# Opening of an eight-core encoder step: the conditioning's shift loaded behind eight FFN tiles that run without it

## The chip, the cores and the metric

The kernel runs on the 8 cores of one Trainium2 chip. Each core computes one prompt stream and two sample streams with all weights; nothing is exchanged between the cores. The metric is the device time of the slowest core, in microseconds (us). An engine is called by its name in the profile: PE is the matrix engine (PEld its weight load), DVE the vector engine, ACT the scalar engine, POOL the general one, SP the queue that issues transfers. A number after L is a line of the kernel before.

## The reference, cut to what matters

One layer: a gated FFN, attention beside a short convolution, and a second gated FFN. The opening computes the conditioning and the first half of the first FFN:

```
mod = silu(c) @ w_ada + b_ada                  # 9 vectors of 1024: shift, scale, gate, three times
h = rmsnorm(x, g_ffn1) * (1 + scale1) + shift1 # every channel, every token
a, b = split(h @ w_ffn1_in)                    # 1024 -> 2 x 2816
(silu(a) * b) @ w_ffn1_out
```

The shift is a vector over channels, so `h @ w` is `(rmsnorm * (1 + scale)) @ w` plus the vector `shift @ w`.

## The kernel before, in words

**Layout.** Activations lie transposed, channels on partitions. The 2176 tokens of a core are five blocks `tb`: four of 512 (one prompt) and one of 128 (two samples). `RX` holds x in fp32, `H` the modulated input in bf16, 8 channel groups `i` of 128 each. The hidden width of 2816 is 22 tiles `j`; one weight tile `w1i j` holds the a and the b half of one j, 1 MB of fp32 in memory that the transfer casts to 512 KB of bf16 in one of 8 slots of `wsall`. An FFN tile (j, tb) is 16 matmuls of 512 columns (8 for a, 8 for b), a silu on ACT (L1429) and a product on DVE (L1589), which leaves the gate in `gv`.

**Order.** `make_plan` writes one list of steps, and each engine walks the list and takes its own steps in order; every engine waits on semaphores and never passes a waiting step. Transfers are issued by two queues: SP has c, x (2 MB a block, `in_x`) and small constants, POOL has the conditioning weights `ada_in` (eight tiles of 1 MB in memory: kind 1 is the scale, kind 0 the shift, four quarters q each) and the FFN weights through the ring (`ring.pump`).

**The opening.** POOL issues scale and shift of quarters 0 and 1, w1i 0 and 1, scale and shift of quarters 2 and 3, then w1i 2; then it waits for x of block 1 (end of the step `consts`) before it issues w1i 3 to 7. SP issues x of block 0 and the constants at once, x of block 1 when the last conditioning tile is in, x of block 2 when w1i 4 is in, and each further block behind the one ahead. The squares of block 0 (ACT, L1382), eight matmuls with ones (L1154) and Ln and Exp on ACT (L1397, L1400) give 1/rms in a PSUM bank. `ada_slice` (PE L1167, DVE L1530 and L1533) computes scale and shift of one quarter, `mod` multiplies x by scale and 1/rms on DVE (L1568, into one of two fp32 buffers `TW`), and ACT adds the shift and writes `H` (L1407). The eight steps `first` (PE L1191) run tiles j = 0 and 1 of block 0 side by side, one channel group at a time as H comes; `first_out` ends them. From then on the order is: block 0 with j = 2 to 6, then blocks 1 to 4 with j = 0 to 6, then j = 7 to 21 over all blocks. `ahead` puts squares, statistics and mods of block tb + 1 between the tiles of block tb. `csum` is a running sum over cached log-gates that DVE, POOL and SP do on the side.

## Time and profile before

| | |
|---|---|
| median of 3 runs | 1837.71 us (1836.91 to 2069.82) |
| profiled execution, span of the slowest core (core 4) | 1836.1 us |
| spans of all cores | 1829.9 to 1836.1 us |
| PE busy in that span | 1768.1 us (96%), 13200 matmuls |
| DVE, ACT, POOL busy | 730.7, 770.9, 346.7 us |
| chain that ended last | PE 92%, DMA 4%, POOL 2%, DVE 1% |

The span runs from the first to the last instruction of one profiled execution on its slowest core; the median is that of separate runs and is 1.6 us longer than this span. The page cuts the span into 40 slices of 45.9 us: PE is busy three tenths of the first and seven tenths of the second, and nine or more of nearly all others.

### The profile page before, as it was taken

How to read it: one execution, taken by the hardware profiler on the slowest of the kernel's cores; microseconds unless marked ns; L12 is line 12 of the kernel's file. 1: busy time of each engine (PE TensorE's matmuls, PEld its weight loads, DVE VectorE, ACT ScalarE, POOL GpSimd, SP SyncE). 2: the span in 40 equal slices, each digit the busy share in tenths (PEclk: the TensorE clock that was granted, in tenths of full speed). 3: DMA queues.
4: the chain of work that ended last, by engine and by line, in shares of the span. 5: the costliest groups of instructions: out<-in, count | busy, mean ns of one | idle time of the engine just before them, and what ended most of it. 6: DMA issues, size and time to landing. Idle time of an engine off the chain costs nothing.

```text
span 1836.1 us, 36381 instructions; the slowest of 8 cores (1829.9 to 1836.1 us)
## 1 busy us (share of the span) xinstructions
PE 1768.1 (96%) x13200; PEld 947.5 (52%) x13200; DVE 730.7 (40%) x1401; ACT 770.9 (42%) x1501; POOL 346.7 (19%) x574
## 2 busy tenths in 40 slices
PE   3799999999998899999999999999999999999997
PEld 1345545555454465656565656665445444544444
DVE  1343233122266445454545445454742223312255
ACT  2563100111266566666666666665751110011134
POOL 2012000111246322111111112112610000000044
PEclk8999999999999999999999999999999999999999
DMA  9803602896227332313133322333223210412113
GB/s 176 203 10 57 108 6 39 136 168 102 70 104 149 72 86 37 85 37 86 36 86 53 89 61 64 70 119 63 100 47 58 35 30 1 81 35 35 18 61 135
DMA packets 42845, 138.01 MB, mean 75 GB/s; under 512 B 5763, under 2 KB 8171, under 8 KB 39827
## 3 DMA queue, kind: packets, MB, share of 16 engines
q0 software_dynamic: 25328, 80.99, 27.0%
q1 hardware_dynamic: 17343, 54.69, 8.4%
q8 instruction: 111, 1.82, 0.4%
q14 instruction: 63, 0.52, 0.1%
HBM read 180.18 MB, written 36.22 MB: 118 GB/s over the span
## 4 chain that ended last, share of the span: by engine, by line
PE 92%; DMA 4%; POOL 2%; DVE 1%; issue 1%; ACT 0%; DVEq 0%; SPq 0%; POOLq 0%; ACTq 0%
PE pb L1204 34%; PE pb L1237 21%; PE pb L1226 21%; PE pb L1289 6%; PE pb L1303 4%; PE pb L1250 3%; DMA RG<-w_ada 2%; DMA wsall<-w1i 1%; PE pb L1285 1%; PE pb L1180 1%; DMA RX<-xT 1%; POOL RX L1851 0%; PE pb L1358 0%; PE pb L1325 0%; PE pb L1343 0%
## 5 line engine op out<-in xcount | busy, mean ns | idle before, releaser
L1204 PE MATMUL pb<-H,wsall 128*128 128x512 bf16 (+1 forms) x3488 | 645.2, 347 | 8.6 <-DMA wsall<-w1i 6.0
L1237 PE MATMUL pb<-H,wsall 128*128 128x512 bf16 (+1 forms) x2240 | 494.4, 347 | 6.6 <-ACT RX L1452 4.0
L1204 PEld LDWEIGHTS pb<-H,wsall 128*128 128x128 bf16 x3488 | 311.9, 98 | 339.7 <-issue 14.0
L1502 ACT ACTIVATE RG<-pb 128x512 bf16<-128x512 f32 (+3 forms) x688 | 349.0, 530 | 185.6 <-PE pb L1289 137.8
L1226 PE MATMUL pb<-RG,wsall 128*128 128x512 bf16 (+1 forms) x2080 | 387.7, 348 | 1.7 <-DVE RX L1619 1.0
L1429 ACT ACTIVATE tw<-pb 128x512 bf16<-128x512 f32 (+1 forms) x218 | 115.5, 531 | 601.4 <-PE pb L1204 596.0
L1589 DVE TENSOR_TENSOR RG<-pb,tw 128x512 bf16<-128x512 f32 (+1 forms) x218 | 132.7, 611 | 475.5 <-PE pb L1204 422.2
L1226 PEld LDWEIGHTS pb<-RG,wsall 128*128 128x128 bf16 x2080 | 186.5, 98 | 199.7 <-issue 4.9
L1237 PEld LDWEIGHTS pb<-H,wsall 128*128 128x128 bf16 x2240 | 198.0, 97 | 157.5 <-issue 12.4
L1303 PEld LDWEIGHTS pb<-RX,RG 128*128 128x128 bf16 x2176 | 140.3, 98 | 103.2 <-issue 2.3
L1289 PE MATMUL pb<-RX 68*128 68x512 bf16 (+1 forms) x570 | 189.2, 346 | 3.6 <-DMA RX<-fd 3.6
L1619 DVE SCALAR_TENSOR_TENSOR RX<-pb,DER,RX 128x512 f32<-128x512 f32 (+1 forms) x192 | 110.8, 593 | 175.0 <-PE pb L1226 170.6
L1303 PE MATMUL pb<-RX,RG 128*128 128x65 bf16 x2176 | 170.5, 193 | 1.5 <-POOL RG L1969 1.5
L1969 POOL TENSOR_SCALAR_AFFINE_SELECT RG<-RG 128x128 bf16<-128x128 bf16 x248 | 88.8, 360 | 410.8 <-ACT RG L1502 407.8
L1913 POOL TENSOR_TENSOR scr<-scr 128x512 f32<-128x512 f32 (+1 forms) x84 | 97.3, 1159 | 131.9 <-ACT scr L1389 129.9
L1389 ACT ACTIVATE scr<-RX 128x512 f32<-128x512 f32 (+1 forms) x112 | 64.6, 584 | 101.5 <-DVE RX L1619 95.4
L1407 ACT ACTIVATE H<-tw,MOD 128x512 bf16<-128x512 f32 (+1 forms) x144 | 80.0, 594 | 55.8 <-DVE tw L1568 55.3
L1568 DVE SCALAR_TENSOR_TENSOR tw<-RX,DER,pb 128x512 f32<-128x512 f32 (+1 forms) x144 | 78.8, 586 | 13.8 <-ACT pb L1400 7.9
L1250 PE MATMUL pb<-wsall,H 128*128 128x128 bf16 x1088 | 71.8, 219 | 0.3 <-DVE RG L1802 0.3
L1250 PEld LDWEIGHTS pb<-wsall,H 128*128 128x128 bf16 x1088 | 65.8, 98 | 7.0 <-issue 0.9
L1289 PEld LDWEIGHTS pb<-RX 68*128 68x128 bf16 x570 | 55.3, 98 | 8.9 <-issue 4.0
L1705 DVE SCALAR_TENSOR_TENSOR tw<-RG,CWH,tw 128x512 f32<-128x512 f32 (+1 forms) x80 | 53.9, 674 | 8.8
(141 smaller groups left out, 969.3 us busy)
## 6 DMA issues: line engine op xcount, KB each, us to landing
wsall<-w_in POOLq DMA_DIRECT2D x32, 512.0 KB, 6.6
wsall<-w_ada POOLq DMA_DIRECT2D x28, 512.0 KB, 12.5
wsall<-w1i POOLq DMA_DIRECT2D x22, 512.0 KB, 13.5
wsall<-w2i POOLq DMA_DIRECT2D x22, 512.0 KB, 8.4
RX<-xT SPq DMA_DIRECT2D x4, 2048.0 KB, 11.4
xs<-RX SPq DMA_DIRECT2D x4, 2048.0 KB, 7.4
kT<-RX SPq DMA_DIRECT2D x32, 256.0 KB, 3.2
vo<-RX SPq DMA_DIRECT2D x32, 256.0 KB, 2.3
```

What stands on the lines that cost most here:

```text
L1204: ins = mm(PB[b][:, 0:n], lhsT=v[:, a, i, :], rhs=H[:, i, t0:t0 + n], start=i == 0, stop=i == 7)
L1226: ins = mm(PB[b][:, 0:n], lhsT=WS[slot_of[tiles[q // 2]]][:, o:o + 128], rhs=src[:, q, t0:t0 + n], start=q == 0, stop=q == nk - 1)
L1237: ins = mm(PB[b][:, 0:n], lhsT=v[:, t["half"], i, :], rhs=H[:, i, t0:t0 + n], start=i == 0, stop=i == 7)
L1250: ins = mm(PB[b][:, qi * 128:(qi + 1) * 128], lhsT=H[:, i, ti * 128:(ti + 1) * 128], rhs=v[:, 1, i, :], start=i == 0, stop=i == 7)
L1289: ins = mm(PB[b][:, lo:512], lhsT=k_aug[st][0:68, hh, i * 128:(i + 1) * 128], rhs=q_aug[st][0:68, hh, q0 + lo:q0 + 512], start=True, stop= ...
L1303: ins = mm(ov[:, j, 0:65], lhsT=PT[t["pt"]][:, j * 128:(j + 1) * 128], rhs=v_ext[c % 2][:, i, hh, 0:65], start=t["first"] and j == t["js"][0],
L1429: actv(out=SAB[n_ % 2][:, 0:n], in_=PB[t["ba"]][:, 0:n], func=AF.Silu).then_inc(*act_done.mark(("silu", n_)))
L1502: actv(out=PT[t["pt"]][:, lo:hi], in_=PB[t["bank"]][:, lo:hi], func=AF.Exp).then_inc(*act_done.mark(("exp", t["n"])))
L1589: v.tensor_tensor(out=gv[:, j % 11, t0:t0 + n], in0=PB[t["bb"]][:, 0:n], in1=SAB[n_ % 2][:, 0:n], op=ALU.mult).then_inc(*dve_done.mark(("g ...
L1619: ins = v.scalar_tensor_tensor(out=x_[:, lo:lo + ln_], in0=PB[b][:, lo:lo + ln_], scalar=mod_ap(5, mo, seq_) if ph == 2 else der_ap(3 if p ...
L1913: end(g.tensor_tensor(out=o[:, 0:n], in0=SQF[0][:, 0:n], in1=SQF[t["s"]][:, 0:n], op=ALU.add), ("add", p, tb, i))
L1969: end(g.affine_select(out=pt, in_=pt, pattern=[[1, 128]], compare_op=ALU.is_ge, fill=0.0, base=0, channel_multiplier=-1), ("mask", t["n"]))
```

## The change

The shift's four tiles are issued behind the scale's four tiles, w1i 0 to 3 and x of block 1. A step `bare` multiplies x by scale and 1/rms on DVE and writes `H` directly, without shift. Eight FFN tiles (j = 0 to 3 for blocks 0 and 1) run on that H (`first` and `bare_mm`). Their sums are copied raw in fp32 from PSUM, a by ACT and b by DVE (`bare_out`), into the still empty places of x of block 3 (tiles 0 to 3) and H of blocks 2 and 3 (tiles 4 to 7). When the shift is there, 64 matmuls of 3 columns (`bias`) give shift times weights for j = 0 to 3, H of blocks 0 and 1 is written again with shift (`mod`), tiles j = 4 to 6 of both blocks follow in the usual way, and between them `bare_gate` does silu(a + bias) on ACT and (b + bias) times it on DVE from the copies. Squares, statistics and mods of block 2 stand at the end of this part. Block 2 and later go as before; x of block 3 is issued after gates 0 to 3, and the four `csum` steps start in block 2.

```diff
     add("in_c")
     for q in range(4):
-        add("ada_in", q=q)
-        if q == 1:
-            ring.pump(2)
+        add("ada_in", kind=1, q=q)
+        if q in (0, 1):
+            ring.pump(q + 1)
     add("in_x", tb=0)
     add("in_const")
-    ring.pump(3)
     add("in_x", tb=1)
     add("consts")
+    ring.pump(4)
+    for q in range(4):
+        add("ada_in", kind=0, q=q)
     ring.pump()
     for tb in (2, 3, 4):
         add("in_x", tb=tb)
     add("csb")
 
+    def ada_slice(kind, q, bank):
+        add("ada_slice", kind=kind, q=q, bank=bank, free=list(emptied[bank]))
+        emptied[bank] = [("dve", ("ada_slice", kind, q))]
+
+    def first_mm(q):
+        for k in (2 * q, 2 * q + 1):
+            add("first", i=k)
+
+    def bare_mods(tb, lo, hi):
+        for i in range(lo, hi):
+            add("bare", tb=tb, i=i, bank=nbank[tb])
+
+    def bare_tile(j, tb, steps=False):
+        n = cnt["ffn"]
+        cnt["ffn"] += 1
+        ba, bb = n % 2, 2 + n % 2
+        gates[("w1i", j, tb)] = n
+        bare_of[n] = (j, tb)
+        if n > 1:
+            add("bare_mm", n=n, j=j, tb=tb, ba=ba, bb=bb, steps=steps, free_a=list(emptied[ba]),
+                free_b=list(emptied[bb]))
+        emptied[ba] = [("act", ("bare_a", n))]
+        emptied[bb] = [("dve", ("bare_b", n))]
+        return lambda: add("bare_out", n=n, ba=ba, bb=bb, pe=("first", 7) if n < 2 else ("ffb", n))
+
+    def bare_gates(lo, hi):
+        for n in range(lo, hi):
+            add("bare_gate", n=n, j=bare_of[n][0], tb=bare_of[n][1])
+
+    bare_of = {}
     cnt["stat"] = 3
     for i in range(8):
         n_sq(0, 0, i)
     n_stats(0, 0)
     cnt["stat"] = 1
-
-    def ada_slice(q):
-        bank = (4, 5, 6, 4)[q]
-        add("ada_slice", q=q, bank=bank, free=list(emptied[bank]))
-        emptied[bank] = [("dve", ("ada_slice", q))]
-
-    def first_mm(q):
-        for k in (2 * q, 2 * q + 1):
-            add("first", i=k)
-
-    ada_slice(0)
-    n_mod(0, 0, 0)
-    n_mod(0, 0, 1)
+    ada_slice(1, 0, 4)
+    bare_mods(0, 0, 2)
     for q in range(1, 4):
-        ada_slice(q)
+        ada_slice(1, q, (4, 5, 6, 4)[q])
         first_mm(q - 1)
-        n_mod(0, 0, 2 * q)
-        n_mod(0, 0, 2 * q + 1)
+        bare_mods(0, 2 * q, 2 * q + 2)
     first_mm(3)
-    add("first_out")
-    for j in range(2):
-        gates[("w1i", j, 0)] = j
-        emptied[j] = [("act", ("silu", j))]
-        emptied[2 + j] = [("dve", ("gate", j))]
-    cnt["ffn"] = 2
+    out0, out1 = bare_tile(0, 0), bare_tile(1, 0)
+    out0()
+    out1()
     add("ones")
+    bare_tile(2, 0)()
+    for i in range(8):
+        n_sq(0, 1, i, "dve" if i % 2 == 1 else "act")
+    bare_tile(3, 0)()
+    n_stats(0, 1, on_vec=True)
+    bare_mods(1, 0, 8)
+    bare_tile(0, 1, steps=True)()
+    bare_tile(1, 1)()
+    ada_slice(0, 0, 4)
+    ada_slice(0, 1, 6)
+    for i in range(4):
+        n_mod(0, 0, i)
+    bare_tile(2, 1)()
+    ada_slice(0, 2, 4)
+    ada_slice(0, 3, 6)
+    for i in range(4, 8):
+        n_mod(0, 0, i)
+    add("shift")
+    bare_tile(3, 1)()
+    add("bias", bank=4, free=list(emptied[4]))
+    emptied[4] = [("dve", "bias")]
     many = lambda what, lo, hi: [(what, k) for k in range(lo, hi)]
-    pre = [[[], [], many("sq", 0, 8), [], many("mod", 0, 2), many("mod", 2, 5), many("mod", 5, 8), []],
-           [many("sq", 0, 4), many("sq", 4, 8), [], many("mod", 0, 3), many("mod", 3, 6), many("mod", 6, 8), [], []]]
+    pre = [many("sq", 0, 4), many("sq", 4, 8), [], many("mod", 0, 3), many("mod", 3, 6), many("mod", 6, 8), [], []]
 
     def ahead(tb, j):
-        for what, i in pre[tb > 0][j]:
+        for what, i in pre[j]:
             if what == "sq":
-                n_sq(0, tb + 1, i, "dve" if tb == 0 and i % 2 == 1 else "act")
+                n_sq(0, tb + 1, i)
             else:
                 n_mod(0, tb + 1, i)
 
     add("lfc_in", s=0, hf=0)
     add("lfc_in", s=0, hf=1)
+    for i in range(4):
+        n_mod(0, 1, i)
+    ffn_in("w1i", 4, 0)
+    for i in range(4, 8):
+        n_mod(0, 1, i)
+    ffn_in("w1i", 5, 0)
+    bare_gates(4, 6)
+    ffn_in("w1i", 4, 1)
+    bare_gates(6, 8)
+    ffn_in("w1i", 5, 1)
+    bare_gates(0, 2)
+    ffn_in("w1i", 6, 0)
+    bare_gates(2, 4)
+    for i in range(8):
+        n_sq(0, 2, i, "dve" if i % 2 == 1 else "act")
+    ffn_in("w1i", 6, 1)
+    n_stats(0, 2, on_vec=True)
+    for i in range(8):
+        n_mod(0, 2, i)
     sums = [(0, 0), (0, 1), (1, 0), (1, 1)]
-    for tb in range(5):
+    done_sums = 0
+    for tb in range(2, 5):
         for j in range(JB1):
             if tb < 4:
                 ahead(tb, j)
-            if tb > 0 or j > 1:
-                ffn_in("w1i", j, tb)
-            if tb < 4 and j == (2, 1)[tb > 0]:
-                n_stats(0, tb + 1, on_vec=tb == 0)
+            ffn_in("w1i", j, tb)
+            if tb < 4 and j == 1:
+                n_stats(0, tb + 1)
             if tb < 4 and j == JB1 - 1:
                 ahead(tb, JB1)
-            if tb > 0 and j == 0:
-                add("csum", s=sums[tb - 1][0], hf=sums[tb - 1][1])
-                if tb < 3:
-                    add("lfc_in", s=1, hf=tb - 1)
+            if j == 0 or (tb, j) == (2, 3):
+                s, hf = sums[done_sums]
+                done_sums += 1
+                add("csum", s=s, hf=hf)
+                if s == 0:
+                    add("lfc_in", s=1, hf=hf)
...
+        SHB = SCR[:, 4096:4120]
+        BIAS = CVO[:, 0:24]
+
+        def bare_buf(n, a):
+            if n < 4:
+                o = XOFF[3] + (2 * n + a) * 512
+                return RX[:, o:o + 512]
+            return H[:, 2 * (n - 4) + a, 1024:2048].bitcast(F32)
...
+                elif k == "bias":
+                    b = t["bank"]
+                    pe.wait_ge(dve_done, "shift")
+                    bank_free(t)
+                    for j in range(4):
+                        v = wtile(("w1i", j))
+                        for a in range(2):
+                            o = (j * 2 + a) * 3
                             for i in range(8):
-                                ins = mm(PB[b][:, o:o + 3], lhsT=v[:, j2, i, :], rhs=CSB[:, i * 3:i * 3 + 3],
+                                ins = mm(PB[b][:, o:o + 3], lhsT=v[:, a, i, :], rhs=SHB[:, i * 3:i * 3 + 3],
                                          start=i == 0, stop=i == 7)
-                    ins.then_inc(*pe_done.mark(("ada_slice", q)))
+                    ins.then_inc(*pe_done.mark("bias"))
+                elif k == "bare_mm":
+                    j, tb, n_ = t["j"], t["tb"], t["n"]
+                    t0, n = TBS[tb]
+                    weights_ready(("w1i", j))
+                    for free in (t["free_a"], t["free_b"]):
+                        for who, key in free:
+                            pe.wait_ge(done[who], key)
+                    v = wtile(("w1i", j))
+                    if not t["steps"]:
+                        pe.wait_ge(dve_done, ("bare", tb, 7))
+                    order = [(a, i) for i in range(8) for a in range(2)] if t["steps"] else [
+                        (a, i) for a in range(2) for i in range(8)]
+                    for a, i in order:
+                        if t["steps"]:
+                            pe.wait_ge(dve_done, ("bare", tb, i))
+                        ins = mm(PB[t["bb"] if a else t["ba"]][:, 0:n], lhsT=v[:, a, i, :], rhs=H[:, i, t0:t0 + n],
+                                 start=i == 0, stop=i == 7)
+                    ins.then_inc(*pe_done.mark(("ffb", n_)))
...
-                    pe.wait_ge(act_done, ("mod", 0, 0, i))
+                    pe.wait_ge(dve_done, ("bare", 0, i))
...
+                    if p == 0 and tb < 2:
+                        act.wait_ge(pe_done, ("ffb", 4 * tb + 3))
+                    if p == 0 and tb in (2, 3):
+                        act.wait_ge(dve_done, ("gate", 7))
...
+                elif k == "bare_out":
+                    n_ = t["n"]
+                    act.wait_ge(pe_done, t["pe"])
+                    if n_ > 3:
+                        act.wait_ge(dve_done, ("bare", 1, 7))
+                    actv(out=bare_buf(n_, 0), in_=PB[t["ba"]][:, 0:512], func=AF.Copy).then_inc(
+                        *act_done.mark(("bare_a", n_)))
+                elif k == "bare_gate":
+                    n_, j = t["n"], t["j"]
+                    act.wait_ge(dve_done, "bias")
+                    act.wait_ge(act_done, ("bare_a", n_))
+                    actv(out=bare_buf(n_, 0), in_=bare_buf(n_, 0), func=AF.Silu,
+                         bias=BIAS[:, j * 6:j * 6 + 1]).then_inc(*act_done.mark(("silu", n_)))
...
+                    if t["name"] == "w2i" or n_ > 9:
+                        act.wait_ge(dve_done, ("gate", n_ - 2))
...
+                elif k == "bare":
+                    tb, i, b = t["tb"], t["i"], t["bank"]
+                    t0 = TBS[tb][0]
+                    dve.wait_ge(act_done, ("rstd", 0, tb))
+                    own(("ada_slice", 1, i // 2))
                     v.scalar_tensor_tensor(
+                        out=H[:, i, t0:t0 + 512], in0=xt(i, tb), scalar=der_ap(0, i, 0), in1=PB[b][:, 0:512],
+                        op0=ALU.mult, op1=ALU.mult).then_inc(*dve_done.mark(("bare", tb, i)))
...
+                elif k == "bare_out":
+                    n_ = t["n"]
+                    dve.wait_ge(pe_done, t["pe"])
+                    v.tensor_copy(out=bare_buf(n_, 1), in_=PB[t["bb"]][:, 0:512]).then_inc(
+                        *dve_done.mark(("bare_b", n_)))
+                elif k == "shift":
+                    own(("ada_slice", 0, 3))
+                    dve.wait_ge(pe_done, ("stat", 0, 1))
+                    v.tensor_copy(out=SHB, in_=MOD[:, 0:24]).then_inc(*dve_done.mark("shift"))
+                elif k == "bias":
+                    dve.wait_ge(pe_done, "bias")
+                    v.tensor_copy(out=BIAS, in_=PB[t["bank"]][:, 0:24]).then_inc(*dve_done.mark("bias"))
+                elif k == "bare_gate":
+                    n_, j, tb = t["n"], t["j"], t["tb"]
+                    t0 = TBS[tb][0]
+                    dve.wait_ge(act_done, ("silu", n_))
+                    own("bias")
+                    own(("bare_b", n_))
+                    v.scalar_tensor_tensor(
+                        out=gv[:, j, t0:t0 + 512], in0=bare_buf(n_, 1), scalar=BIAS[:, j * 6 + 3:j * 6 + 4],
+                        in1=bare_buf(n_, 0), op0=ALU.add, op1=ALU.mult).then_inc(*dve_done.mark(("gate", n_)))
...
+                    kind, q = t["kind"], t["q"]
+                    if (kind, q) == (0, 0):
+                        pool.wait_ge(x_in[1], 0)
+                    i = kind * 4 + q
+                    g.dma_start(out=ada_early(kind, q), in_=w_ada[i * 128:(i + 1) * 128, :]).then_inc(
+                        *ada_in[kind][q].mark(0))
...
                 elif k == "in_x":
                     tb = t["tb"]
                     if tb == 1:
-                        sp.wait_ge(ada_in[3], 0)
+                        sp.wait_ge(ada_in[1][3], 0)
                     elif tb == 2:
-                        sp.wait_ge(slot_in[4], ("w1i", 4))
+                        sp.wait_ge(slot_in[5], ("w1i", 5))
                     elif tb > 2:
                         sp.wait_ge(x_in[tb - 1], 0)
+                    if tb == 3:
+                        sp.wait_ge(act_done, ("silu", 3))
+                        sp.wait_ge(dve_done, ("gate", 3))
```

## Rows read from the trace of the kernel before

**Rows 1.** The chain that ended last, to 140 us: start, duration, what.

```profile
6.47 38.10 DMA RG<-w_ada
44.65 10.52 DMA RX<-xT
57.26 20.45 DMA wsall<-w1i
78.11 10.52 PE pb L1204 x48
90.35 24.28 PE pb L1204 x112
114.63 1.73 PE pb L1154 x8
```

**Rows 2.** Busy by stretch, PE: stretch, length, busy, count, granted clock, DMA share, GB/s.

```profile
30.00:40.00 10.00, 5.11 (x42) 0.50 1.05 173
40.00:50.00 10.00, 7.68 (x53) 0.73 1.02 196
...
60.00:70.00 10.00, 7.53 (x28) 0.83 1.04 150
70.00:80.00 10.00, 6.54 (x31) 1.00 0.99 283
```

**Rows 3.** Transfers of single issues at 3.9, 44.6, 55.7 and 66.3 us: last number issue to landing.

```profile
wsall<-w1i POOLq DMA_DIRECT2D x1, 512.0 KB, 25.9
...
RX<-xT SPq DMA_DIRECT2D x1, 2048.0 KB, 10.5
...
wsall<-w1i POOLq DMA_DIRECT2D x1, 512.0 KB, 6.6
...
RX<-xT SPq DMA_DIRECT2D x1, 2048.0 KB, 14.1
```

**Rows 4.** Timeline, 20 to 54 us: start, duration, engine, line, operation, [idle before].

```profile
21.62 0.95 PE L1167 MATMUL pb<-CSB,RG 128*128 128x3 bf16 x32
21.87 1.28 ACT L1397 ACT_TABLE_LOAD   x1 [3.62 <-PE pb L1154]
23.16 0.60 ACT L1397 ACTIVATE tw<-pb 128x512 f32<-128x512 f32 x1
...
28.60 0.24 DVE L1530 TENSOR_TENSOR MOD<-pb,BADA 128x6 f32<-128x6 f32 x2 [28.60 <-DMA BFt<-b_f]
...
32.65 3.57 PE L1191 MATMUL pb<-H,wsall 128*128 128x512 bf16 x8 [5.37 <-ACT H L1407]
...
38.47 0.99 PE L1167 MATMUL pb<-CSB,RG 128*128 128x3 bf16 x32 [2.25 <-DMA RG<-w_ada]
39.32 3.18 PE L1191 MATMUL pb<-H,wsall 128*128 128x512 bf16 x8
...
45.64 5.15 PE L1191 MATMUL pb<-H,wsall 128*128 128x512 bf16 x16
```

**Rows 5.** Timeline, 55 to 75 us: squares, statistics, loads of tables, mods.

```profile
55.26 2.50 DVE L1522 TENSOR_TENSOR scr<-RX 128x512 bf16<-128x512 f32 x4 [0.53 <-DMA RX<-xT]
...
58.01 1.89 PE L1154 MATMUL pb<-scr,ones_bf 128*128 128x512 bf16 x8 [1.48 <-ACT tw L1429]
...
61.95 0.60 ACT L1400 ACTIVATE pb<-tw 128x512 f32<-128x512 f32 x1
...
62.47 12.18 PE L1204 MATMUL pb<-H,wsall 128*128 128x512 bf16 x48 [2.58 <-DMA wsall<-w1i]
...
66.45 1.28 ACT L1429 ACT_TABLE_LOAD   x1 [3.89 <-PE pb L1204]
...
72.46 1.40 DVE L1568 SCALAR_TENSOR_TENSOR tw<-RX,DER,pb 128x512 f32<-128x512 f32 x2
73.29 1.38 ACT L1407 ACTIVATE H<-tw,MOD 128x512 bf16<-128x512 f32 x2 [1.54 <-DVE tw L1568]
74.11 0.75 DVE L1568 SCALAR_TENSOR_TENSOR tw<-RX,DER,pb 128x512 f32<-128x512 f32 x1 [0.26 <-ACT H L1407]
```

**Rows 6.** Groups of one shape, whole span: busy, mean ns, idle before.

```profile
L1714 DVE TENSOR_TENSOR tw<-pb,tw 128x512 f32<-128x512 f32 x32 | 22.1, 690 | 2.4
...
L1701 DVE TENSOR_SCALAR tw<-RG,CWH 128x512 f32<-128x512 f32 x32 | 15.6, 487 | 3.4
...
L1731 DVE SCALAR_TENSOR_TENSOR RG<-tw 128x512 bf16<-128x512 f32 x22 | 15.2, 693 | 29.4 <-ACT tw L1479 16.5 <-ACT tw L1472 12.2 <-ACT RG L1502 0.6
L1442 ACT ACTIVATE RX<-pb 128x512 f32<-128x512 f32 x64 | 37.9, 596 | 20.4 <-PE pb L1303 14.6 <-PE pb L1285 4.2 <-PE pb L1289 1.5
```

**Rows 7.** Busy by stretch: PE, weight load, DVE, ACT, POOL, clock, DMA, GB/s.

```profile
50.00:60.00 10.00, 6.29 (x28) 2.37 (x26) 4.99 (x9) 5.07 (x9) 2.65 (x5) 1.00 0.53 147
```

**Rows 8.** The chain that ended last on core 6, where it reaches block 3's statistics.

```profile
115.86 1.73 PE pb L1154 x8
```

**Rows 9.** Span and mean granted clock of two cores.

```profile
core 4: 1836.1 us, clock 0.988
...
core 6: 1831.5 us, clock 0.990
```

60 lines of the change are left out of this document (23 added, 37 removed).

## The prediction

> **What bounds the kernel now.** I read the chain of waits first, then the opening's timeline on PE, then the times of single transfers. The chain goes through PE alone from 78.11 us on, with 92% of the whole span on PE; ahead of that it is made of transfers: 38.10 us on conditioning tiles, 10.52 on x of block 1, 20.45 on w1i 3 to 6 [rows 1]. So what counts is when PE starts the first tile of block 2, (0,2): all that follows it is the same in both kernels, and by then both have done the 14 tiles j = 0 to 6 of blocks 0 and 1. A tile costs PE 10.52 / 3 = 3.51 us after a pause and 24.28 / 7 = 3.47 in a run. Statistics of block 3 start at 114.63 behind (1,2), and tile (0,2) therefore starts at 90.35 + 5 x 3.47 = 107.7 us [rows 1]. Between 30 and 80 us PE was busy little more than half to three quarters of the time, partly at the lower of its two clocks [rows 2]. 32 full-width matmuls of `first` took 3.57 + 3.18 + 5.15 us in pieces [rows 4]; 48 took 12.18 us where the clock was low at the restart and 10.52 where it was not [rows 1, 5]: a restart at 1.2 GHz costs 1.66 us.
>
> **Part one: an earlier first stretch.** `first` needed the first ten tiles of POOL's queue (eight of conditioning, two of weights) and now needs six. The fifth landed at 3.87 + 25.9 = 29.8 [rows 3] and the tenth at 44.6 [rows 1], 2.96 us a tile, so the sixth is there at 32.8. x of block 1, which SP issues behind it, moves by four tiles, from 44.65 to 32.8. The first multiplier does not come earlier: DVE waits to 28.60 for the last small constant, BFt [rows 4], which keeps its place in SP's queue. The first bare product then ends at 29.8 (0.24 and 0.17 us of small work and 0.70 for half of a pair of 1.40 [rows 4, 5]; the ACT pass of 0.7 is gone), and PE starts there, not at 32.65. `first` is 32 matmuls: eight at the low clock 3.57, eight at 3.18, sixteen at 3.45, and two slices of 16 small matmuls, half of 0.99 each: it ends at 41.0, not 50.8. This is a gain of 9.8 us at that point.
>
> **Part two: the bare tiles.** After `first` PE waits for the two copies from PSUM (DVE 0.69, ACT 0.60 [rows 6]; a plain copy of DVE from PSUM has no row; 0.49, the pass over SBUF alone, is its lower end) and a hand-over, 0.9; tiles (2,0) and (3,0) end at 48.8. x of block 1 took 10.52 us beside one weight tile [rows 3]; it is now beside two, so 32.8 + 10.5 + 3.0 = 46.3. Squares, four on each of DVE and ACT, take 2.50 [rows 5], to 48.8, and with a hand-over of 0.2 and 1.73 for statistics [rows 1] it is 50.8. Ln and Exp, 0.60 each and small gaps, need no load of a table now as no silu stands between: 52.1. Eight bare products at 0.70 are the pace of tile (0,1), since PE needs less for a pair of matmuls: 58.3. Then tile 61.8, two slices 62.75, tile 66.2, two slices 67.15, tile 70.6. The shift's tiles do not hold this up: issued at 46.9, the first lands 6.6 later [rows 3] and the fourth some 10 after that, 63.5, and the last slices want it at 66.2. All four go to POOL's queue ahead of w1i 4 to 7, with the same bytes in all, so the last of them end when they did; w1i 5, two tiles behind the shift, is in at 69.5, and x of block 2, issued then, takes 14.1 us beside weights [rows 3]: 83.6, wanted at 94. On ACT and DVE this part adds 16 products in bare form and 16 copies; where PE waits for none, they cost nothing, as both engines are busy for 5 of the 10 us from 50 to 60 [rows 7].
>
> The 16 mods of blocks 0 and 1 must be done as well. DVE does two in 1.40 and starts the third 1.65 us after the first, because ACT has to empty the buffer [rows 5]: four take 3.1 on DVE and 0.8 more on ACT. Those of block 0, groups 4 to 7, start at 67.6 and end at 70.7; shift copy 0.1, then the bias matmuls: 64 at 0.99 / 32, 2.0 us [rows 4], on PE with nothing beside them. PE starts (4,0) at 72.9.
>
> **Part three: two new waits.** The first: mods 0 to 3 of block 1 run under (4,0); then gate (4,0) stands in DVE's queue ahead of mods 4 to 7. It waits for the silu, which stands behind ACT's mods (77.0) and needs a load of a table, 1.28 [rows 5], and 0.60: 78.9. DVE is free at 79.7, the last mods need 3.9 more: H of block 1 is complete at 83.6. PE has finished (5,0) at 79.8 and waits 3.8 us for it. The bare gates behind it (0.69 each on DVE [rows 6], 0.6 on ACT) fit beside tiles of 3.45. Four tiles: 97.4.
>
> The second: squares of block 2 stand on DVE behind gate (6,0) and two bare gates. The tile (6,0) ends at 93.95 and its gate at 94.75; 94.75 + 1.4 + 2.5 = 98.65, so PE waits 1.5 us and does statistics to 100.6. Load of a table, Ln, Exp: 2.65 us (as from 59.90 to 62.55 before [rows 5]). Then eight mods with nothing between: three periods of 1.65, 1.40, and 0.8 on ACT, 7.2 us. **H of block 2 is complete at 110.5, and PE stands for 10 us.** In the kernel before these steps are spread under tiles of the block ahead and cost PE nothing.
>
> **The sum.** (0,2) starts at 110.6 in place of 107.7: +2.9. The restart after 10 us of idle is at the low clock, +1.7; after the 3.8 us it may be or not, half of 1.7: +0.8. Together +5.4, so a span of 1836.1 + 5.4 = 1841.5, and with the 1.6 by which the median stands above this span, 1843. x of block 3 is issued behind gate (3,0) at 96.2 and lands near 105, its squares start on ACT after 110: hidden, by 5 us or more; `csum` likewise. If that cover were gone, DVE's queue would hold the gates of block 2.
>
> By the page "ScalarE: Activation LUTs" of the Trainium skill, section "What ACT_TABLE_LOAD costs", a switch is followed by a drain and costs about 2.66 us in all. This speaks against the change, which has two switches on its critical path; it would add 2.8 us, giving 1846. This trace disagrees: Ln starts at 23.16, right at the end of a load of 1.28 from 21.87 [rows 4], and I keep 1.28.
>
> **Bounds.** Bare product: 0.60 to 0.75, on the path 8 times, -0.8 to +0.4. x of block 1 lands 1 earlier (both queues share) to 3 later (POOL's two tiles first, and x alone slow): -0.2 to +3. Low clock in `first` to its end: 32 at 0.446 = 14.3, +4 there, of which +2 gets through. Restarts: -2.5 to +2. Slowest of eight cores: core 6 reached the statistics of block 3 at 115.86 [rows 8], later than core 4, but ended 4.6 us earlier [rows 9]; another draw of later pauses gives -3 to +1. I take the middle values where rows name them.
>
> **Rivals.**
> 1. *The clock stays low (slower).* PE starts earlier but in pieces: the wait for copies, for statistics, the step-wise tile (0,1). Before, it stayed at 0.50 from 30 to 40 us, and 0.73 from 40 to 50, under such a pattern [rows 2]. If it stays so until tile (3,0), that tile ends at 59 and not 48.8, with 10 us passed on: 1853. Decides: the granted clock between 40 and 50 us, low or full. Against: from 39.32 and 45.64 on, PE ran near the full rate soon after dense work set in. The page "TensorE: Matmul & The Clock Gate" of the Trainium skill, section "HAM oscillation — how this bites in real kernels", says that gaps in PE's work drop the clock again and each is paid anew; the restart at 62.47 agrees. Chance 0.13.
> 2. *The gain is kept (faster).* If PE reaches the first gated tile (4,0) by 66 and not 72.9 (x of block 1 shares evenly, mods hide, no pause at 79.8) and DVE has slack to bring squares early, the second wait starts some 8 us earlier: (0,2) at 102, 1830 to 1833. For: DVE and ACT are about half idle there. Against: both queues are in order, and 14 tiles plus 10 us of pure wait leave little. Chance 0.17.
> 3. *The transfers do not move.* x of block 1 lands at 50 or later, as w1i 2 and 3 go first: up to +4, 1847. Against: one weight tile more costs about 3 us, not 8 [rows 3]. Chance 0.10.
>
> The forecast as summed, 1838 to 1847, has 0.60. The range 1832 to 1851 takes in rival 3, most of rival 2 and the edge of rival 1. Two per cent is 37 us, about what a measurement of this kernel can tell from no change; no case reaches it but a pile of failures: faster 0.01, within 0.97, slower 0.02.
>
> **What would show it.** Right: `first` ends near 41; (4,0) starts near 73; PE idles 3 to 4 us ahead of (4,1) with ACT's mod as releaser; and about 10 us ahead of (0,2), near 110; the chain of waits leaves the transfers early and goes through DVE and ACT. Wrong: x of block 1 later than 48; a low clock after 45; PE waiting for a transfer after 50; or (0,2) before 105.

## The result, and the profile after

Over 17 runs of each, the changed kernel takes 1846.95 us (median) and the kernel before 1837.71: a ratio of 1.0056, 95% interval 1.004 to 1.0072. That is 9.2 us slower. The forecast was 1843, 5.4 slower: sign and range held, the size was 3.8 us short. Some runs, of the kernel before as well, have the clock of a die's four cores low for long and take 60 to 340 us more, and the ratios leave them out. The profiled execution spans 1844.6 us on core 0, its slowest core. In rows of another kernel than the one before, a number after L is a line of that kernel.

The opening went as laid out. The timeline of PE in the kernel after, core 0 (start, duration, engine, line, operation, [idle before <- releaser]), answers to [rows 4, 5] and to the first part of [rows 1]:

```profile
30.35 3.57 PE L1286 MATMUL pb<-H,wsall 128*128 128x512 bf16 x8 [7.09 <-DVE H L1650]
...
37.07 3.61 PE L1286 MATMUL pb<-H,wsall 128*128 128x512 bf16 x16
41.63 7.07 PE L1262 MATMUL pb<-H,wsall 128*128 128x512 bf16 x32 [0.94 <-DVE RX L1656]
48.70 1.89 PE L1221 MATMUL pb<-scr,ones_bf 128*128 128x512 bf16 x8
52.97 8.66 PE L1262 MATMUL pb<-H,wsall 128*128 128x512 bf16 x32 [2.38 <-DVE H L1650]
...
70.33 1.75 PE L1244 MATMUL pb<-scr,wsall 128*128 128x3 bf16 x64 [0.18 <-DVE scr L1661]
71.95 7.07 PE L1299 MATMUL pb<-H,wsall 128*128 128x512 bf16 x32
82.83 15.66 PE L1299 MATMUL pb<-H,wsall 128*128 128x512 bf16 x64 [3.81 <-ACT H L1506]
99.89 1.89 PE L1221 MATMUL pb<-scr,ones_bf 128*128 128x512 bf16 x8 [1.40 <-DVE scr L1630]
111.90 9.90 PE L1299 MATMUL pb<-H,wsall 128*128 128x512 bf16 x32 [10.13 <-ACT H L1506]
121.64 1.89 PE L1221 MATMUL pb<-scr,ones_bf 128*128 128x512 bf16 x8
123.36 13.98 PE L1299 MATMUL pb<-H,wsall 128*128 128x512 bf16 x64
138.51 10.52 PE L1299 MATMUL pb<-H,wsall 128*128 128x512 bf16 x48 [1.17 <-ACT tw L1537]
148.86 0.61 PE L1221 MATMUL pb<-scr,ones_bf 128*128 128x128 bf16 x8
```

Read it from the right: the brackets. `first` ends at 40.7 and not 50.8, and up to 79 us PE has no pause but 0.94, 2.38 and 0.18 us. Then come four pauses, of 3.81, 1.40, 10.13 and 1.17 us, none of which the kernel before has behind 82 us. Two of them are followed by slow matmuls: 64 in 15.66 us where 64 take 13.98 further down, and 32 in 9.90 where 32 take 7.07 (+2.8). The last row is the one to keep in mind: the statistics of block 4. The kernel before reaches them at 140.37 us on its slowest core, and from there on both slowest cores need 1695.7 us to the end of their spans. So the whole difference between these two cores, 8.5 us, has arisen by then. Other cores need other times for the rest: 1689.9 to 1695.7 before and 1692.2 to 1696.6 after, with the same work. The mean of the eight spans differs by 10.9 us, of which 8.8 have arisen by then. So a gain of one or two microseconds at that row need not be seen in the time, which is that of the slowest core. Below, "marker" is the start of these statistics, as the mean of the eight cores: 139.5 us before (136.95 to 141.59), 148.3 after (147.8 to 148.9).

Windows of core 0 after (stretch, length, busy and count of PE, PEld, DVE, ACT, POOL, granted clock, DMA share, GB/s) answer to [rows 2, 7]:

```profile
30.00:40.00 10.00, 9.65 (x62) 4.32 (x63) 5.99 (x14) 0.00 (x0) 0.00 (x0) 0.71 1.05 228
40.00:50.00 10.00, 9.05 (x43) 3.78 (x41) 5.59 (x10) 4.36 (x8) 4.24 (x8) 1.00 0.69 175
...
80.00:90.00 10.00, 7.17 (x26) 3.00 (x27) 5.40 (x9) 5.92 (x10) 0.00 (x0) 0.83 0.00 0
90.00:100.00 10.00, 8.61 (x41) 3.76 (x40) 7.12 (x12) 6.19 (x11) 0.00 (x0) 1.00 0.09 26
100.00:110.00 10.00, 1.77 (x8) 0.58 (x6) 4.92 (x8) 6.53 (x9) 0.00 (x0) 0.70 0.72 241
```

Between 30 and 50 us PE is busy 18.7 us where it was 12.8 before. The clock is full from 40 to 50, so rival 1 is out. The DMA share is near zero from 80 to 100, so no transfer has any part in the first two new pauses; from 100 to 110 x of block 3 is on its way, but the chain below has no transfer in the third.

What has is seen in the 60 longest pieces of the chain of waits of core 0 after (start, duration, what), of which four stretches stand here:

```profile
73.97 0.76 DVE tw L1705
75.51 0.70 issue
76.21 1.28 ACT L1537
78.20 0.69 DVE RG L1721
78.89 0.67 DVE tw L1705
79.64 0.73 ACT H L1506
80.47 0.76 DVE tw L1705
81.97 0.73 ACT H L1506
82.83 10.49 PE pb L1299 x40
...
101.85 1.28 ACT L1492
104.54 0.76 DVE tw L1705
105.38 0.73 ACT H L1506
...
111.04 0.73 ACT H L1506
111.90 9.90 PE pb L1299 x32
...
133.23 1.27 DVE RG L1731
```

In [rows 1] the chain was DMA and then PE alone. Now it goes from ACT to DVE and back: the load of silu's table (L1537, 1.28) and gate (4,0) ahead of the last mods of block 1; then the load for Ln (L1492) and eight mods for block 2 with PE idle; and at 133.23 the second column sum (L1731), the cause of the last pause.

### The profile page after: what moved, and what is told of

The parts are those of the page before. It is cut to its first block, busy times and chain, and to the rows that moved or that the text cites. A ratio compares the mean times of both kernels' runs of the same rounds, so it can differ in the third digit from the quotient of the medians.

```text
span 1844.6 us, 36576 instructions; the slowest of 8 cores (1840.4 to 1844.6 us)
## 1 busy us (share of the span) xinstructions
PE 1771.9 (96%) x13264; PEld 949.3 (51%) x13264; DVE 750.3 (41%) x1431; ACT 770.5 (42%) x1503; POOL 345.5 (19%) x574
## 4 chain that ended last, share of the span: by engine, by line
PE 92%; DVE 2%; ACT 2%; DMA 2%; issue 1%; SPq 0%; POOL 0%; DVEq 0%; ACTq 0%; POOLq 0%
PE pb L1299 32%; PE pb L1332 22%; PE pb L1321 21%; PE pb L1384 6%; PE pb L1398 4%; PE pb L1345 3%; DMA BFt<-b_f 1%; PE pb L1262 1%; PE pb L1380 1%; DVE tw L1705 1%; ACT H L1506 1%; PE pb L1275 1%; PE pb L1286 1%; PE pb L1453 0%; PE pb L1420 0%
## 5 line engine op out<-in xcount | busy, mean ns | idle before, releaser
L1299 PE MATMUL pb<-H,wsall 128*128 128x512 bf16 (+1 forms) x3392 | 627.0, 347 | 15.3 <-ACT H L1506 13.9
L1332 PE MATMUL pb<-H,wsall 128*128 128x512 bf16 (+1 forms) x2240 | 494.3, 347 | 6.6 <-ACT RX L1560 4.0
L1299 PEld LDWEIGHTS pb<-H,wsall 128*128 128x128 bf16 x3392 | 303.2, 98 | 336.7 <-issue 23.1
L1537 ACT ACTIVATE tw<-pb 128x512 bf16<-128x512 f32 (+1 forms) x212 | 111.9, 529 | 604.6 <-PE pb L1299 597.4
L1721 DVE TENSOR_TENSOR RG<-pb,tw 128x512 bf16<-128x512 f32 (+1 forms) x212 | 128.8, 609 | 468.6 <-PE pb L1299 422.5
L1332 PEld LDWEIGHTS pb<-H,wsall 128*128 128x128 bf16 x2240 | 198.0, 97 | 157.5 <-issue 12.3
## 6 DMA issues: line engine op xcount, KB each, us to landing
wsall<-w_ada POOLq DMA_DIRECT2D x28, 512.0 KB, 12.8
RX<-xT SPq DMA_DIRECT2D x4, 2048.0 KB, 12.1
```

What stands on the lines that cost most here:

```text
L1299: ins = mm(PB[b][:, 0:n], lhsT=v[:, a, i, :], rhs=H[:, i, t0:t0 + n], start=i == 0, stop=i == 7)
L1332: ins = mm(PB[b][:, 0:n], lhsT=v[:, t["half"], i, :], rhs=H[:, i, t0:t0 + n], start=i == 0, stop=i == 7)
L1537: actv(out=SAB[n_ % 2][:, 0:n], in_=PB[t["ba"]][:, 0:n], func=AF.Silu).then_inc(*act_done.mark(("silu", n_)))
L1721: v.tensor_tensor(out=gv[:, j % 11, t0:t0 + n], in0=PB[t["bb"]][:, 0:n], in1=SAB[n_ % 2][:, 0:n], op=ALU.mult).then_inc(*dve_done.mark(("g ...
```

## The experiments

All times are medians, all ratios are to the kernel before on the same chip; the kernel before took 1838.8, 1838.5 and 1840.3 us on the three chips of the experiments. The theory put to the test (T): the opening did gain the 10 us of the shift's transfers, and DVE and ACT work that lay under PE's tiles has come to lie ahead of them: 16 second mods, table loads, block 2's statistics and mods. Its rivals: the transfers were not worth 10 us; the extra work of PE (64 bias matmuls) is what costs; the low clock after the pauses is what costs.

**The transfers' worth.** The kernel before with the four transfers of the shift taken out. The shift takes scale's weights, so the computed shift is not the reference's.

```diff
-                        v = ada_early(kind, q).rearrange("p (j k n) -> p j k n", j=2, k=8)
+                        v = ada_early(1, q).rearrange("p (j k n) -> p j k n", j=2, k=8)
...
-                    for kind in (1, 0):
+                    for kind in (1,):
```

> The kernel before, with the four shift tiles of the first FFN not loaded at all (the slices read the scale's tiles twice, so shift takes the scale's values). It gives what the transfers alone are worth, with no copies, no second mods and no bias. Theory A (before 78 us the kernel before waits for transfers, four tiles are 12 us): statistics of block 3 start 10 to 12 us earlier than at 114.6, ratio 0.993 to 0.995. Theory B (another wait stands right behind the transfers, DVE or x of block 2): 2 to 6 us, ratio 0.997 to 0.999.

Measured: 1827.52, ratio 0.9949 (0.9933 to 0.9964); marker 128.4. The transfers are worth 11.1 us at the marker and 9 to 11 in the time (by the ratio and by the medians). So there was something to win, and the change gave back all of it and 9 us more: some 20 at the marker.

**Bias matmuls.** One matmul in place of 64; the bias is then not shift times weights.

```diff
-                    for j in range(4):
-                        v = wtile(("w1i", j))
-                        for a in range(2):
-                            o = (j * 2 + a) * 3
-                            for i in range(8):
-                                ins = mm(PB[b][:, o:o + 3], lhsT=v[:, a, i, :], rhs=SHB[:, i * 3:i * 3 + 3],
-                                         start=i == 0, stop=i == 7)
+                    v = wtile(("w1i", 0))
+                    ins = mm(PB[b][:, 0:24], lhsT=v[:, 0, 0, :], rhs=SHB[:, 0:24], start=True, stop=True)
```

> The changed kernel with 1 matmul in place of the 64 that compute shift times weights, so that the eight bare tiles get a wrong bias. Theory A (they are on the chain): mods of block 1 start 1.7 us earlier, and the statistics of blocks 2 and 3 too, at about 98.0 and 119.5 us in place of 99.6 and 121.3. Theory B (the shift, the transfers of w1i 4 or DVE hold the stretch anyway): under 0.5 us.

One run: 1845.55; marker 146.0, 2.3 earlier than in the changed kernel. The term of 2.0 in the sum was about right. PE's extra work is a quarter of the loss, not its bulk.

**Order alone: tile (6,0) ahead of (4,1).**

```diff
     ffn_in("w1i", 5, 0)
+    ffn_in("w1i", 6, 0)
     bare_gates(4, 6)
     ffn_in("w1i", 4, 1)
     bare_gates(6, 8)
     ffn_in("w1i", 5, 1)
     bare_gates(0, 2)
-    ffn_in("w1i", 6, 0)
```

> The changed kernel with tile (6,0) moved ahead of (4,1), so that PE has a tile to do while the mods of block 1 are finished. Theory A (PE stands because nothing covers the mods of block 1, then of block 2): the 3.8 us ahead of (4,1) shrink to under 1, no low clock follows, the statistics of block 2 start at about 96 in place of 99.9 us, because DVE's squares now end last, and (0,2) starts near 108 in place of 111.9. Time 4 to 6 us under the changed kernel, ratio to the kernel before 1.002 to 1.004. Theory B (DVE and ACT are full from 72 us on and set the start of block 2, so PE's waits only move): the wait ahead of block 2 grows by what is saved, ratio 1.0056 as before.

Measured: 1846.01, ratio 1.0047 (1.0029 to 1.0064); marker 144.9. PE in core 3 of this kernel:

```profile
82.67 10.52 PE L1299 MATMUL pb<-H,wsall 128*128 128x512 bf16 x48 [0.85 <-ACT tw L1537]
95.91 3.47 PE L1221 MATMUL pb<-scr,ones_bf 128*128 128x512 bf16 x8 [2.72 <-DVE scr L1630]
109.52 8.67 PE L1299 MATMUL pb<-H,wsall 128*128 128x512 bf16 x32 [10.14 <-ACT H L1506]
```

The pause of 3.8 shrinks to 0.85 and the matmuls behind it run at the full rate (10.52 for 48). More than half of this is gone by (0,2), which starts 2.0 us earlier than on core 3 of the changed kernel: the wait for squares grows from 1.4 to 2.7, and the eight statistics matmuls take 3.47 in place of 1.89 (on two other cores they still take 1.89). The restart behind the long pause is 1.2 us cheaper here, 8.67 after 9.89. At the marker the traces differ by 3.4 us, the medians by less than 1. One microsecond of this is lost behind the marker: the cores need 1695.6 us from there to the end on average, and 1694.6 in the changed kernel. What makes that stretch vary is open, and the ratio, 1.0029 to 1.0064, does not part the two theories; the trace has signs of both.

**Order alone: statistics and mods of block 2 under the tiles.**

```diff
+    for i in range(8):
+        n_sq(0, 2, i, "dve" if i % 2 == 1 else "act")
     ffn_in("w1i", 4, 1)
+    n_stats(0, 2, on_vec=True)
     bare_gates(6, 8)
     ffn_in("w1i", 5, 1)
+    for i in range(4):
+        n_mod(0, 2, i)
     bare_gates(0, 2)
     ffn_in("w1i", 6, 0)
     bare_gates(2, 4)
-    for i in range(8):
-        n_sq(0, 2, i, "dve" if i % 2 == 1 else "act")
+    for i in range(4, 8):
+        n_mod(0, 2, i)
     ffn_in("w1i", 6, 1)
-    n_stats(0, 2, on_vec=True)
-    for i in range(8):
-        n_mod(0, 2, i)
```

> The changed kernel with squares and statistics of block 2 moved ahead of, and behind, tile (4,1), and its mods put between (5,1), (6,0) and (6,1). Theory A (order): the wait of 10.1 us ahead of (0,2) falls to 3 to 6 us, (0,2) starts near 107 in place of 111.9, less of the low clock follows: ratio 1.001 to 1.004. Part may come back because gate (3,0) and so x of block 3 come later. Theory B (DVE and ACT are full): the gates fall behind, PE waits for banks instead, and (0,2) starts where it did: ratio 1.005 to 1.007.

Measured: 1845.24, ratio 1.0043 (1.0027 to 1.0059); marker 145.4. PE in core 3, then ACT and DVE:

```profile
82.11 5.30 PE L1301 MATMUL pb<-H,wsall 128*128 128x512 bf16 x16 [3.82 <-ACT H L1508]
...
107.81 9.58 PE L1301 MATMUL pb<-H,wsall 128*128 128x512 bf16 x32 [8.26 <-ACT H L1508]
118.24 1.89 PE L1223 MATMUL pb<-scr,ones_bf 128*128 128x512 bf16 x8 [0.85 <-ACT scr L1479]
```

```profile
89.27 1.28 ACT L1494 ACT_TABLE_LOAD   x1 [2.96 <-PE pb L1223]
...
91.88 1.28 ACT L1531 ACT_TABLE_LOAD   x1
...
94.00 1.42 DVE L1673 SCALAR_TENSOR_TENSOR RG<-H,CVO 128x512 bf16<-128x512 f32 x2 [5.72 <-ACT H L1531]
```

The pause falls only from 10.1 to 8.3, and a new one of 0.85 (2.85 on core 4) appears, as x of block 3 waits for gates 0 to 3, which come later now. Statistics begin 12 us earlier and H of block 2 is complete only 4 us earlier. The two engines are not full: from 72 to 108 us DVE is busy 21.8 of 36 us and ACT 26.2. It is the order in their queues that holds the mods up. Ln now stands between silus, so its table load and the one back to silu lie ahead of gates and mods that PE waits for, and not behind them; DVE stands for 5.72 us meanwhile, and mods 4 to 7 come behind five gates. So this order wins little; whether a better one would have won more with all the work still there was not tried. The next step was to take work away.

**The clock.** 40 matmuls that nobody reads, behind the statistics of block 2, to bridge the pause of 10 us.

```diff
     n_stats(0, 2, on_vec=True)
+    add("dummy", n=40, bank=7, free=list(emptied[7]))
+    emptied[7] = [("pe", "dummy")]
     for i in range(8):
         n_mod(0, 2, i)
```

> The changed kernel with 40 added matmuls of 512 columns (ones times H of block 1, into a free bank, result unused) between the statistics of block 2 and tile (0,2), where PE stood for 10.1 us. Theory A (the restart runs at the low clock): the wait shows as work, the clock stays at its upper level, tiles (0,2) and (1,2) take 7.0 us in place of 9.9 (core 0) or 8.4 (core 4), and the time falls by 1.5 to 3 us; ratio 1.004 to 1.005. Theory B (the low clock is no cost as ACT and DVE set the pace there): the tiles are quicker but the statistics of block 3 start as late as before, ratio 1.0056.

Measured: 1848.61, ratio 1.0059 (1.0036 to 1.0082). PE in core 3:

```profile
101.47 8.80 PE L1240 MATMUL pb<-H,ones_bf 128*128 128x512 bf16 x40
111.78 7.07 PE L1307 MATMUL pb<-H,wsall 128*128 128x512 bf16 x32 [1.51 <-ACT H L1514]
```

The 32 matmuls take 7.07 and not 9.90, and the marker is at 145.8, 2.5 us earlier. The time is not lower at all: the three runs behind the ratio are 1846.38 to 1849.09, and their spans are 1842.2 us in the mean of the eight cores, as in 15 runs of the changed kernel. So the trace shows what the low clock costs at that place, and the time does not confirm it here. In the traced execution 0.8 us of the 2.5 are lost behind the marker again, and the slowest core (6) has a restart of 2.6 us at (4,1) in place of 1.7; the rest is open.

**The column sum.** The second `csum` one block later.

```diff
-            if j == 0 or (tb, j) == (2, 3):
+            if j == 0 or (tb, j) == (3, 3):
```

> The changed kernel with the second csum step moved from (j 3, block 2) to (j 3, block 3); nothing else moves. Theory A (the wait of 1.17 us ahead of (6,2), which all cores of the changed kernel show, comes from this scan of 1.3 us on DVE, which delays a mod, ACT behind it and a silu): the wait is gone, and from the statistics of block 3 to those of block 4 it is 26.0 us as in the kernel before, not 27.2. Theory B (it comes from x of block 3 or from loads of tables, which are late after the long wait): the wait stays at 1.2 us.

One run: 1846.69, marker 147.5. From the statistics of block 3 to those of block 4 it is 26.2 us on every core (121.67 to 147.85 on core 3), 27.2 in the changed kernel and 25.9 before; the pause of 1.17 is gone. In DVE's queue the scan (1.27 at 133.23 in the chain above) stood between a gate and the next mods of block 3, and ACT's mods and silu came later by it.

**Work taken away: the shift added in place.** The bare H of blocks 0 and 1 is complete but for the shift. In place of the second mods (DVE from x, then ACT) DVE adds the shift to H in bf16.

```diff
+                elif k == "hshift":
+                    dve.wait_ge(pe_done, ("ffb", 4 * tb + 3))
...
+                    v.tensor_scalar(out=H[:, i, t0:t0 + 512], in0=H[:, i, t0:t0 + 512],
+                                    scalar1=mod_ap(0, i, 0), scalar2=None, op0=ALU.add)
...
```

> The changed kernel with the 16 second mods of blocks 0 and 1 (each a product on DVE and an addition on ACT) replaced by an addition of the shift to H in place on DVE in bf16. Theory A (the wait ahead of (4,1) is the second set of mods): it goes from 3.8 to 0 us, and (4,1) to (6,1) end near 93; the squares of block 2 then end near 95, so the statistics of block 2 start at about 95 in place of 99.6. The wait of 10.1 us ahead of block 2 stays. 4 to 6 us under the changed kernel: ratio 1.002 to 1.004. Theory B (an addition in bf16 takes DVE 0.6 us or more each, as with other passes over 512 columns): half of that.

Measured: 1840.92, ratio 1.0022 (0.9975 to 1.007); marker 141.9. DVE and PE in core 3:

```profile
72.45 1.13 DVE L1668 TENSOR_SCALAR H<-H,MOD 128x512 bf16<-128x512 bf16 x4
```

```profile
72.10 20.88 PE L1303 MATMUL pb<-H,wsall 128*128 128x512 bf16 x96
94.47 1.89 PE L1225 MATMUL pb<-scr,ones_bf 128*128 128x512 bf16 x8 [1.49 <-DVE scr L1634]
106.48 8.78 PE L1303 MATMUL pb<-H,wsall 128*128 128x512 bf16 x32 [10.13 <-ACT H L1510]
```

Four groups take 1.13 us on DVE alone; four mods took 3.1 on DVE with ACT between. 96 matmuls run from (4,0) on without a pause and at the full clock, in 20.88 us. By the medians six of the nine us lost are back, though the interval is wide; the last experiment below narrows it. The 10.13 stands, as it must: nothing was done about block 2.

**The pieces together.** The shift in place; silu's table loaded ahead of the bias; bare gates earlier; squares of block 2 ahead of (4,1), its statistics behind (5,1), its mods under (6,0) and (6,1); the column sum later. The cut leaves out the lines taken away and the two edits shown above; this kernel is called v1 below.

```diff
+    add("table", func="silu")
     add("bias", bank=4, free=list(emptied[4]))
...
+    shifts(1, 0, 8)
+    bare_gates(4, 6)
     ffn_in("w1i", 4, 0)
+    bare_gates(6, 8)
+    bare_gates(0, 1)
     ffn_in("w1i", 5, 0)
+    bare_gates(1, 4)
+    for i in range(8):
+        n_sq(0, 2, i, "dve" if i % 2 == 1 else "act")
     ffn_in("w1i", 4, 1)
     ffn_in("w1i", 5, 1)
+    add("table", func="ln")
+    n_stats(0, 2, on_vec=True)
+    for i in range(4):
+        n_mod(0, 2, i)
     ffn_in("w1i", 6, 0)
+    for i in range(4, 8):
+        n_mod(0, 2, i)
     ffn_in("w1i", 6, 1)
```

> The changed kernel with all waits of its own covered: the shift is added to H in place on DVE; bare gates run ahead of x of block 2; the table of silu is loaded ahead of the bias and that of Ln ahead of the statistics; statistics of block 2 stand behind (5,1), its mods under (6,0) and (6,1); the second csum in block 3. Theory A (the loss is order alone): PE waits 2 to 4 us ahead of block 2 in place of 10.1, (0,2) starts at 97 to 100 against 107.7 in the kernel before, block 4's statistics near 131; 7 to 10 us under the kernel before, ratio 0.9945 to 0.9965. Theory B (DVE and ACT are full between 72 and 100 us): PE waits for gates instead, and (0,2) starts at 104 or later: ratio 0.998 to 1.001.

Measured: 1858.89, ratio 1.0074 (1.0033 to 1.0115), and that is not one distribution: two of the 12 runs gave 1832.0 and 1832.4, nine 1855 to 1860, one 2052. The spans of the two slowest cores in the profiled execution, and core 2 and core 0 in the window from 110 to 260 us (columns as above):

```profile
core 2: 1857.6 us, clock 0.973
core 3: 1853.9 us, clock 0.974
```

```profile
110.00:260.00 150.00, 149.95 (x769) 70.04 (x767) 39.41 (x76) 37.51 (x79) 20.69 (x29) 0.81 0.34 53
```

```profile
110.00:260.00 150.00, 148.78 (x873) 74.22 (x886) 47.23 (x86) 37.40 (x79) 20.96 (x29) 1.00 0.33 53
```

Six cores are as fast as hoped (1824.0 to 1829.1 us), though the pause is 5.1 us and not 2 to 4, and the marker of these six 133.8 and not 131. Two were granted 0.81 of the clock over that whole stretch, from about 109 to 269 us, did 769 matmuls instead of 873, and ended 27 and 31 us behind the mean of the six. Only this one of the nine was traced; the spans and mean clocks of the others look the same. That raised a second question, for which the same kernel ran once more, with two variants beside it.

> The kernel of v1_cover once more, beside the next two and on the same chip, as their yardstick. Theory R (restart): pairs of cores fall to a granted clock of 0.81 for about 160 us because all cores restart dense work at 99.4 us after a pause of only 5.1 us. Theory D (density): they fall because the work from 72 to 94 us has lost its pauses. Theory C (chip): it is one chip's disturbance and has nothing to do with the kernel. By R and D the stage of 0.81 is seen again in most runs (median 1850 to 1865, undisturbed runs at 1832); by C it is about as rare as in the kernel before, and the median is 1832.

Measured on another chip: 1833.24, ratio 0.9958 (0.9945 to 0.9971), all five runs between 1832.6 and 1834.3; no core shows a stretch at 0.81, the clock is 1.00 from 110 to 260 us on all eight. By the expectations this speaks for theory C. But on the first chip the kernel before had such a run once in 23 (1861.19 us, cores 2 and 3 at 0.974 and 0.969) and the one with the shift in place once in 11, against nine in 12 for v1; the changed kernel had one in 17 (1867.75). So neither the kernel alone nor the chip alone brings it about. What sets it off stays open.

**The last pause.** v1 still has one of 5.1 us ahead of (0,2). Once it is bridged with 24 matmuls that nobody reads, once shortened by putting all eight mods ahead of silu and gate of (6,0):

```diff
     ffn_in("w1i", 6, 1)
+    add("dummy", n=24, bank=7, free=list(emptied[7]))
+    emptied[7] = [("pe", "dummy")]
```

```diff
-    for i in range(4):
+    for i in range(8):
         n_mod(0, 2, i)
     ffn_in("w1i", 6, 0)
-    for i in range(4, 8):
-        n_mod(0, 2, i)
     ffn_in("w1i", 6, 1)
```

> v1_cover with 24 matmuls of 512 columns on an idle PSUM buffer, whose result nobody reads, in the pause of 5.1 us ahead of (0,2). They end before H of block 2 is there (99.26 us), so PE starts (0,2) when it did, at the full clock: 7.07 us for 32 matmuls in place of 9.66, so the statistics of block 3 start some 2.5 us earlier, and undisturbed runs give 1829.5 to 1832. Theory R: without a pause no core falls to 0.81, median near 1830. Theory D: more work in the same time, so the stage of 0.81 is at least as frequent as in v1_again, median 1850 to 1870. Theory C: as rare as in the kernel before.

> v1_cover with all eight mods of block 2 ahead of silu and gate of (6,0) on DVE and ACT. In v1_cover a table load of 1.28, a silu of 0.6 and a gate stand between mods 3 and 4, so H of block 2 should be complete at 96.1 and not 99.26; then the silu of (6,0), whose buffers (0,2) writes to, is the last to come, 96.1 + 1.28 + 0.6 = 98.0, so the pause is 3.7 us in place of 5.1 and undisturbed runs come out 1.4 us lower, 1830.6. If the pause were set by something else: no change, 1832. Theory R: a pause is still there, the stage of 0.81 in as many runs as in v1_again. Theory D: likewise. Theory C: rare.

Measured: bridged 1831.46, ratio 0.9948 (0.9933 to 0.9962), marker 131.9; shortened 1831.62, ratio 0.9949 (0.9936 to 0.9962), marker 132.9; v1 on the same chip 135.1. PE in core 0 of v1, bridged, and shortened:

```profile
100.16 9.95 PE L1306 MATMUL pb<-H,wsall 128*128 128x512 bf16 x32 [5.12 <-ACT H L1513]
```

```profile
94.12 5.34 PE L1247 MATMUL pb<-H,ones_bf 128*128 128x512 bf16 x24
99.41 7.07 PE L1314 MATMUL pb<-H,wsall 128*128 128x512 bf16 x32
```

```profile
98.72 8.75 PE L1304 MATMUL pb<-H,wsall 128*128 128x512 bf16 x32 [3.87 <-ACT tw L1542]
```

Both went as worked out: 9.95 falls to 7.07, and the pause falls from 5.1 to 3.9 with the silu as releaser. Here the low clock's 2.9 us are seen in the trace and 1.8 of them in the medians, close to the edge of what five runs tell. After the shortened pause seven cores paid a restart, and core 4 none:

```profile
98.44 7.07 PE L1304 MATMUL pb<-H,wsall 128*128 128x512 bf16 x32 [3.87 <-ACT tw L1542]
```
Neither showed a stretch at 0.81 on this chip, so they say nothing on its cause.

**Adding up.** Shift in place and the column sum later, nothing else.

> e8_inplace and e3_csum together: shift added in place to H of blocks 0 and 1, second column sum one tile later. If the two gains are apart from one another: 1840.9 - 1.2 = 1839.7, statistics of block 4 at 139.0 to 143.1 us, no wait on the conditioning tile ahead of tile (4,3). If the column sum only hides behind another wait: 1840.9. The pause of 10.1 us ahead of (0,2) stays. Theory R says a restart after a long pause does no harm: the stage of 0.81 is rare; theory D: rarer than in v1_again, since the waits of 1.5 and 10 us stand; theory C: rare.

Measured: 1839.27, ratio 0.9995 (0.9985 to 1.0004), marker 140.7, 25.9 us from the statistics of block 3 to those of block 4. The two gains (6.4 and 1.2 at the marker) add up; the times of the two steps come from two chips, and only their ratios can be compared. With the pause of 10 us still there, the kernel is as fast as before. From here to v1 the marker falls by another 5.6 us (140.7 to 135.1) and the median on the same chip by 6.0, by order and table loads moved, which were not told apart.

## Why the prediction was right, and where it fell short

**First stretch: right.** 29.8 was forecast for PE's first FFN matmul and 41.0 for the end of `first`; it was 30.35 and 40.7. x of block 1 was forecast for 46.3 and landed at 44.2 (12.1 us from its issue at 32.05; [rows 3] has 10.5 and 14.1). The two microseconds brought the tiles (2,0) and (3,0) nothing, as squares only had to be there by 48.7.

**Bare tiles: right within 1 us.** (4,0) was forecast for 72.9 and started at 71.95. The plain copy of DVE from PSUM, for which no row stood, took 0.69: the upper of the two bounds, and the value taken. No table was loaded for the statistics of block 1: Ln started at 50.69.

**First new wait: its length right, its sequel mis-sized.** 3.8 was forecast and 3.81 measured, by the step named: gate (4,0) behind the table load (78.9 forecast for the silu's end and the gate's start, 78.20 measured), four mods behind it. The low clock afterwards was put at half of 1.7; all eight cores paid it, six of them this much: 15.66 for 64 matmuls that take 13.98 at the full clock, 1.7, and two of them 2.6. That is 0.9 us short in the sum. Half a restart is the wrong price where the slowest of eight cores counts. On a single core it can stay away: core 4 of the shortened variant paid nothing after 3.87 us, nor did core 4 of the kernel before after 3.46, where 48 matmuls behind 2.58 had taken 12.18 [rows 5]:

```profile
78.11 10.52 PE L1204 MATMUL pb<-H,wsall 128*128 128x512 bf16 x48 [3.46 <-DMA wsall<-w1i]
```

**Second new wait: right.** 1.5 forecast, 1.40 measured, then 10 forecast, 10.13 measured. (0,2) started at 111.90 and not 110.6: the 1.7 of low clock at (4,1), which the sum adds apart, less 0.4 by which the steps up to there were quicker.

**The restart after it: mis-sized.** 1.7 was taken from [rows 5]; it was 2.6 to 2.8 on six cores (9.90 - 7.07 on core 0) and 1.3 on the two that had paid most at the first restart. The timeline of PE on core 4 after:

```profile
112.34 8.36 PE L1299 MATMUL pb<-H,wsall 128*128 128x512 bf16 x32 [10.13 <-ACT H L1506]
```

[rows 5] is one draw of something that varied between 1.3 and 3.0 behind the pauses of 10.1 us here, and the time belongs to the slowest core, which drew high: 1.1 us short.

**"`csum` likewise hidden": wrong.** This is the step that failed outright. The sum named DVE's queue as what would be hit if the cover went, and then gave the column sum no price. The second one stood ahead of three mods of block 3 in a stretch where DVE and ACT, handing mods over, pace PE. It cost a pause of 1.17 on every core and 1.3 at the marker. Moved alone it gave back 1.05 of the 1.3 between the two rows of statistics, moved in the in-place kernel all of it.

Together at the marker: 0.4 less than forecast up to (0,2) without the clock (111.90 - 107.7 - 1.7 = 2.5, forecast 2.9), then 1.7, 2.8 and 1.3: 8.3 of the 8.5 between the two slowest cores. So sign and path were right, while the two restarts and the column sum were 3.3 us too low together. The remaining 0.7 of the 9.2 lies between span and median.

**The table load.** The changed kernel has Ln at 103.15, right behind a load of 1.28 from 101.85, once more. The page "ScalarE: Activation LUTs" of the Trainium skill, section "What ACT_TABLE_LOAD costs", adds a drain to each load and would have given 1846, nearer to the result than 1843, but for a wrong reason: both loads took what the row said, and what was missing lay elsewhere.

**The rivals.** The clock between 40 and 50 us was 1.00: rival 1 did not happen there, though both long pauses were paid, 1.7 and then 2.8; those of 1.40 and 1.17 cost no clock. The section "HAM oscillation — how this bites in real kernels" of the page "TensorE: Matmul & The Clock Gate" of the Trainium skill says that gaps in PE's work drop the clock again and that each is paid anew; for the two long pauses the trace agrees. Rival 3 is out by the 44.2. Rival 2 was out for this change, but its mechanism, block 2 brought early enough, is what v1 and its two variants do, and their 1831.5 lies where it said. Its condition, (4,0) by 66 us, was met in none of them (72.4 in v1), and none got there with all the work still in the queues, so the number agrees by other means.
